# Two transformer blocks on one core: operands on lines of 256 bytes, one joint ScalarE table, and the first block's loop written out

### What does this kernel compute?

```python
def first_block(x, norm_g, w_in, ..., w_out, final_g):
    for layer in range(DEPTH):
        h = rms_norm(x, norm_g[layer])
        p = h @ w_in[layer]
        ...
        x = x + jnp.concatenate([a, b], axis=-1) @ w_out[layer]
    return rms_norm(x, final_g)

def second_block(x, c, ...):
    for l in range(DEPTH):
        shift, scale, gate = _adaln(c, ada_w[l, 0], ada_b[l, 0])
        h = _rmsnorm(x, norm_g[l, 0]) * (1.0 + scale) + shift
        if l % 2 == 0:
            p = h @ ab_w_in[j]
            ...
            mix = jnp.concatenate([y_a, y_b], axis=-1) @ ab_w_out[j]
        else:
            p = h @ cd_w_in[j]
            ...
            mix = jnp.concatenate([y_c, y_d], axis=-1) @ cd_w_out[j]
        x = x + gate * mix
        shift, scale, gate = _adaln(c, ada_w[l, 1], ada_b[l, 1])
        h = _rmsnorm(x, norm_g[l, 1]) * (1.0 + scale) + shift
        x = x + gate * _conv_ffn(h, ffn_w_up[l], ffn_conv_w[l], ffn_conv_b[l], ffn_w_down[l])
    return _rmsnorm(x, final_g)
```

### What does the change do?

All tensors that TensorE reads as split weights or activations in the large products (`stock` with `h` and `head` in it, the pairs, `out_parts`, `ff`) start at a multiple of 256 bytes. The loads of ScalarE's Ln table, which were caused by a dummy activation, become an explicit load of a set that has Ln and Exp. The sum of squares is issued in two halves, after the first and the second group of the first tile's products in place of before the fourth. The shares of the shift are computed by GpSimd at the end of `project_out`, behind its fold, in place of in the stage behind; the weight loads no longer wait for it. The head's remainder is computed earlier on VectorE. The loop over the first block's layers is written out, with names and addresses by layer.

```diff
+LINE = 256
+LN_EXP = "natural_log_exp_and_others"
 class Ahead:
+    def shares(self, pool, shift, place):
+        nc, m = self.nc, self.m
+        shift = shift.rearrange("p (k o) -> p k o", o=1).to_broadcast([P, KD, P])
+        nc.gpsimd.tensor_tensor(place, m.first[:, 0], shift, ALU.mult).then_inc(self.shared, 1)
+        for n, half in enumerate((4, 2, 1)):
+            pool.wait_ge(self.shared, n + 1)
+            to = place[:, 0:half] if half > 1 else m.share[:].rearrange("p (k w) -> p k w", k=1)
+            nc.gpsimd.tensor_tensor(to, place[:, 0:half], place[:, half:2 * half], ALU.add).then_inc(self.shared, 1)
     def table(self, act):
-        self.nc.scalar.activation(self.junk[:], self.m.eps[:], ACT.Ln).then_inc(self.tabled, 1)
+        self.nc.scalar.preload_act_table_set(LN_EXP)
...
 class NormedHalves (first_products):
         for k in range(KD):
-            if k == 3:
-                if self.pair:
-                    self.sum(pe, 6, 1, 0)
-                    self.sum(pe, 7, 0, 1)
-                else:
-                    self.sum(pe, 7)
+            if k == 1:
+                self.gathered(pe, 6 if self.pair else 7, 1 if self.pair else 0)
+            if k == 2:
+                self.whole(pe, 6 if self.pair else 7, 1 if self.pair else 0, 0)
+            if k == 4 and self.pair:
+                self.gathered(pe, 7, 0)
+                self.whole(pe, 7, 0, 1)
...
             if k == 3 and self.shift is not None:
-                pe.wait_ge(self.multiplied, 4)
-                nc.tensor.matmul(m.ps[:, 5, 0:1], m.acc[:, 0, 0:P], m.ones[:, 0:1], start=True, stop=True,
+                nc.tensor.matmul(m.ps[:, 5, 0:1], m.share[:], m.ones[:, 0:1], start=True, stop=True,
...
 def project_out(...):
-            pair = two_halves(c.enter_context(nc.sbuf_tensor(f"{name}_pair", [P, 2, 2, kt, P], F32R)))
+            pair = two_halves(c.enter_context(nc.sbuf_tensor(f"{name}_pair", [P, 2, 2, kt, P], F32R, align_bytes=LINE)))
...
             @block.gpsimd
             def _(pool):
                 ahead.fold(pool)
+                if gain is not None:
+                    pool.wait_ge(following, 16)
+                    if not whole:
+                        pool.wait_ge(finished, 2)
+                    elif two is not None:
+                        pool.wait_ge(finished, two.steps)
+                    ahead.shares(pool, shift, place)
...
-                    if t == KD - 1:
+                    if t == KD:
                         ahead.table(act)
-                    if t == KD and gain is not None:
-                        act.wait_ge(following, 16)
-                        ahead.head_upper(act)
+                        if gain is not None:
+                            act.wait_ge(following, 16)
+                            ahead.head_upper(act)
...
 def first_block(nc, m, a):
-    with nc.Fori(0, DEPTH) as layer:
+    for layer in range(DEPTH):
...
-                        gain=m.gain_next, two=NextGain(nc, m, layer))
+                        gain=m.gain_next, shift=m.modf[:, 0, 0:8], two=NextGain(nc, m, layer))
...
 def program(...):
-        m.stock_at = -(-nc.sbuf_base // 32) * 32
-        stock = sb("stock", [P, STOCK])
+        m.stock_at = -(-nc.sbuf_base // LINE) * LINE
+        c.enter_context(nc.sbuf_tensor("stock", [P, STOCK], F32, align_bytes=LINE))
...
 the stages behind a norm (project, ffn, fourier_and_conformer):
-                ring.load(sp, split, w, 8, spared=norm.multiplied)
+                ring.load(sp, split, w, 8)
...
-                norm.shares(pool)
```

More of the change, by code:

```diff
@@ L117, in square, with gathered, whole @@
                 .then_inc(self.squared, 1)
-    def sum(self, pe, bank, chain=0, n=0):
-        self.nc.tensor.matmul(self.m.ps[:, bank], self.m.ones[:], self.m.acc[:, chain], start=True, stop=False)
+    def gathered(self, pe, bank, chain=0):
+        self.nc.tensor.matmul(self.m.ps[:, bank], self.m.ones[:], self.m.acc[:, chain], start=True, stop=False,
+                              skip_group_check=True)
+    def whole(self, pe, bank, chain=0, n=0):
         pe.wait_ge(self.squared, n + 1)
-        self.nc.tensor.matmul(self.m.ps[:, bank], self.m.ones[:], self.sq[:, chain], start=False, stop=True)\
+        self.nc.tensor.matmul(self.m.ps[:, bank], self.m.ones[:], self.sq[:, chain], start=False, stop=True,
+                              skip_group_check=True)\
             .then_inc(self.summed, 1)
@@ L151, in _ @@
             def _(pe):
-                norm.sum(pe, 6)
+                norm.gathered(pe, 6)
+                norm.whole(pe, 6)
             @block.scalar
@@ L179, in __init__ @@
         self.sq = c.enter_context(nc.sbuf_tensor(f"{name}_sq", [P, 2, self.chains, T], F32))
-        self.junk = c.enter_context(nc.sbuf_tensor(f"{name}_junk", [P, 1], F32))
-        self.squared, self.freed, self.high, self.low, self.head_high, self.head_low, self.tabled = (
-            sem("t_" + x) for x in ("squared", "freed", "high", "low", "head_high", "head_low", "tabled"))
+        self.squared, self.freed, self.high, self.low, self.head_high, self.head_low, self.shared = (
+            sem("t_" + x) for x in ("squared", "freed", "high", "low", "head_high", "head_low", "shared"))
     def square(self, act, k):
@@ L236, in at, with load @@
         return self.slots[t % len(self.slots)]
-    def load(self, sp, split, w, tiles, first=0, spared=None):
+    def load(self, sp, split, w, tiles, first=0):
         n = len(self.slots)
@@ L242, in load @@
                 sp.wait_ge(split, t - n + 1 - self.ready)
-            elif t >= n and spared is not None:
-                sp.wait_ge(spared, 1)
             sp.dma_start(self.at(t), w(t)).then_inc(self.loaded[t % n], 16)
@@ L280, in open @@
             sem("n_" + x) for x in ("high", "low", "read", "scaled", "rounded", "left", "fixed"))
[L281 to L295, removed]
+        self.shifted, self.biased = (sem("n_" + x) for x in ("shifted", "biased"))
     def prepare(self, act, beside):
@@ L489, in project_in @@
 def project_in(nc, m, layer, gains, norm):
-    with stage(nc, "pin") as sem, ExitStack() as c:
-        raw = c.enter_context(nc.sbuf_tensor("pin_raw", [P, KD, P], F32))
+    with stage(nc, f"pin{layer}") as sem, ExitStack() as c:
+        raw = c.enter_context(nc.sbuf_tensor(f"pin_raw{layer}", [P, KD, P], F32))
         ring = Ring([m.first[:, 0], m.first[:, 1], raw[:]], sem, 2, 1)
-        pair = [m.head] + two_halves(c.enter_context(nc.sbuf_tensor("pin_pair", [P, 2, 2, KD, P], F32R)))
-        root = c.enter_context(nc.sbuf_tensor("pin_root", [P, T], F32))
+        pair = [m.head] + two_halves(c.enter_context(nc.sbuf_tensor(f"pin_pair{layer}", [P, 2, 2, KD, P], F32R, align_bytes=LINE)))
+        root = c.enter_context(nc.sbuf_tensor(f"pin_root{layer}", [P, T], F32))
         tables_in = sem("tables_in")
-        tmp = c.enter_context(nc.sbuf_tensor("pin_swap", [P, T], F32))
-        vt = c.enter_context(nc.sbuf_tensor("pin_vt", [P, 2, T + 2 * HALF], F32))
+        tmp = c.enter_context(nc.sbuf_tensor(f"pin_swap{layer}", [P, T], F32))
+        vt = c.enter_context(nc.sbuf_tensor(f"pin_vt{layer}", [P, 2, T + 2 * HALF], F32))
         zeroed = sem("zeroed")
@@ L738, in dilated_attention @@
     scale = DH ** -0.5
-    with stage(nc, "dil") as sem, ExitStack() as c:
-        pt = c.enter_context(nc.sbuf_tensor("dil_pt", [P, 4, T], F32))
+    with stage(nc, f"dil{layer}") as sem, ExitStack() as c:
+        pt = c.enter_context(nc.sbuf_tensor(f"dil_pt{layer}", [P, 4, T], F32))
         m.rowtmp = pt[0:8]
-        m.rowsecond = c.enter_context(nc.sbuf_tensor("dil_second", [8, T], BF16))
-        m.negmax = c.enter_context(nc.sbuf_tensor("dil_negmax", [96, T], BF16))
-        m.negmax_c = c.enter_context(nc.sbuf_tensor("dil_negmax_c", [96, T], BF16))
+        m.rowsecond = c.enter_context(nc.sbuf_tensor(f"dil_second{layer}", [8, T], BF16))
+        m.negmax = c.enter_context(nc.sbuf_tensor(f"dil_negmax{layer}", [96, T], BF16))
+        m.negmax_c = c.enter_context(nc.sbuf_tensor(f"dil_negmax_c{layer}", [96, T], BF16))
         zeroed, masked, picked = sem("zeroed"), sem("masked"), sem("picked")
[L746 to L749, removed]
+        m.sel = c.enter_context(nc.sbuf_tensor(f"sel{layer}", [96, HEADS, P], BF16))
+        mx = c.enter_context(nc.sbuf_tensor(f"dil_mx{layer}", [P, GROUPS, TT, HEADS], F32))
+        rec = c.enter_context(nc.sbuf_tensor(f"dil_rec{layer}", [P, T], F32))
+        both = c.enter_context(nc.sbuf_tensor(f"dil_both{layer}", [P, 2, T], F32))
         scored, reduced, rowed, split = sem("scored"), sem("reduced"), sem("rowed"), sem("split")
@@ L995, in mla_attention @@
     nq, nkv = QL // P, KL // P
-    with stage(nc, "mla") as sem, ExitStack() as c:
+    with stage(nc, f"mla{layer}") as sem, ExitStack() as c:
         def sb(name, shape, dt=F32):
-            return c.enter_context(nc.sbuf_tensor("mla_" + name, shape, dt))
```

(43 more changed lines are left out.)

32 lines of the change are left out of this document (16 added, 16 removed).

### Where does the old version spend its time?

One profiled execution on the slowest core, in us unless ns is written; L12 is line 12 of the kernel. 1 busy time (PEld: TensorE's weight loads), 2 busy tenths in 40 slices (PEclk: granted clock), 3 DMA queues, 4 the chain that ended last, 5 costly groups with the idle time before them and its releaser, 6 DMA issues. The chain is left out here.

```text
span 2716.4 us, 43937 instructions
## 1 busy us (share of the span) xinstructions
PE 2533.1 (93%) x18596; PEld 1990.4 (73%) x18620; DVE 1560.7 (57%) x2233; ACT 975.8 (36%) x1454; POOL 319.5 (12%) x254
## 2 busy tenths in 40 slices
PE   6999999989999999999879897899989998999898
PEld 4888766668887666788658785688878766788786
DVE  5375378743653787555546566754455696654422
ACT  5223225542222245543544233433322423433321
POOL 1000030110000301200532220200003101100011
PEclk9999999999999999999889998999999998999999
DMA  4332223223332231222100003323334212223231
GB/s 148 94 93 93 95 94 136 70 90 95 98 94 95 94 136 65 80 100 85 64 6 4 3 4 125 116 94 98 117 142 179 65 54 70 86 93 97 93 110 49
DMA packets 56998, 239.45 MB, mean 88 GB/s; under 512 B 6560, under 2 KB 7328, under 8 KB 48224
## 3 DMA queue, kind: packets, MB, share of 16 engines
q1 hardware_dynamic: 56800, 236.61, 25.1%
HBM read 232.39 MB, written 4.19 MB: 87 GB/s over the span
## 5 line engine op out<-in xcount | busy, mean ns | idle before, releaser
L467 PE MATMUL banks<-h,head 128*128 128x512 f32 x1776 | 416.1, 390 | 0.0
L467 PEld LDWEIGHTS banks<-h,head 128*128 128x128 f32 x1776 | 332.9, 188 | 69.7
L467 PE MATMUL banks<-h,pin_pair 128*128 128x512 f32 x1488 | 354.3, 396 | 0.0
L467 PEld LDWEIGHTS banks<-h,pin_pair 128*128 128x128 f32 x1488 | 278.0, 188 | 66.8
L467 PE MATMUL banks<-h,ff_pair 128*128 128x512 f32 x1296 | 306.8, 395 | 0.0
L467 PEld LDWEIGHTS banks<-h,ff_pair 128*128 128x128 f32 x1296 | 243.4, 188 | 58.7
L3077 DVE TENSOR_TENSOR ff<-ff_c,ff 128x512 fp32r<-128x512 f32 x44 | 30.5, 692 | 212.9 <-ACT ff L3065 211.5
L454 DVE TENSOR_TENSOR head<-first,head 128x1024 fp32r<-128x1024 f32 x74 | 90.5, 1222 | 104.9 <-ACT head L447 104.9
L467 PE MATMUL banks<-h,pab_pair 128*128 128x512 f32 x504 | 116.2, 389 | 0.0
L447 ACT ACTIVATE head<-first 128x1024 fp32r<-128x1024 f32 x74 | 78.1, 1055 | 92.5 <-PE banks L467 92.5
L467 PEld LDWEIGHTS banks<-h,pab_pair 128*128 128x128 f32 x504 | 94.5, 188 | 19.6
(11 more groups left out here) (582 smaller groups left out, 4916.1 us busy)
## 6 DMA issues: line engine op xcount, KB each, us to landing
first<-in_w_in SPq DMA_DIRECT2D x64, 512.0 KB, 3.5
first<-in_ffn_up SPq DMA_DIRECT2D x56, 512.0 KB, 3.7
dn_raw<-in_ffn_down SPq DMA_DIRECT2D x16, 1408.0 KB, 6.7
dil_ring<-in_ada_w SPq DMA_DIRECT2D x20, 1024.0 KB, 7.0
pin_raw<-in_w_in SPq DMA_DIRECT2D x32, 512.0 KB, 3.5
ff_raw<-in_ffn_up SPq DMA_DIRECT2D x28, 512.0 KB, 3.6
mla_ada_ring<-in_ada_w SPq DMA_DIRECT2D x12, 1024.0 KB, 9.7
first<-in_ab_in SPq DMA_DIRECT2D x22, 512.0 KB, 3.5
```

The lines of the kernel that those rows point to most:

```text
L467: mm = nc.tensor.matmul(bank, w(a, k), x(b, k), start=k == 0 and i == 0, stop=k == kt - 1 and i == 2)
```

### How fast was the old version?

| what | value |
|---|---|
| time, median of 3 runs | 2718.95 us (2718.83 to 2721.77) |
| the profiled execution: time, span | 2718.22 us, 2716.4 us |
| mean granted TensorE clock | 0.97 |
| TensorE busy | 2533.1 us, 93% of the span |
| VectorE, ScalarE, GpSimd busy | 57%, 36%, 12% |
| products of L467 from h with pin_pair, ff_pair | 1488, 1296; mean 396 and 395 ns |
| products of L467 from h with head, pab_pair, cd_pair | 1776, 504, 144; mean 390, 389, 389 ns |
| products of the down projection from ff with dn_half | 704 in L478, L482, L485 |
| table loads of ScalarE in L131 | 8, of 1283 ns |
| TensorE's waits in L411 and L415 | 13.7 us in all |

### What was expected?

TensorE, busy for 93% of the span, was taken to set the end. The terms summed as 2719 - 23 - 11 - 4 + 19.5 = 2700 us; the forecast given was 2699 us, range 2687 to 2709.

### Did it help?

| | before | after |
|---|---|---|
| time, median | 2719.97 us (2718.83 to 2721.77, 4 runs) | 2679.29 us (2678.44 to 2681.70, 4 runs) |
| the profiled execution's span | 2716.4 us | 2676.7 us |
| mean granted TensorE clock | 0.97 | 0.972 |
| TensorE busy | 2533.1 us | 2510.3 us |

The account below looks back on a forecast made before the run.

Parts of the forecast that it names:

- the pace of the large products: TensorE's 128x512 products: with all starts on lines of 256 bytes, 3,690 products run 6.3 ns faster each, 23 us less.
- other table loads give 2 us: Table loads other than the one between Ln and Exp at a norm's start: 2 us less.
- GpSimd's late sums: Share sums behind the fold lengthen out1's second pass by 4.6 us, oab and ocd by 3.2 us, each plus 2.5 us.
- The start of a norm: TensorE's 13.7 us of waits in L411 and L415: no table load between Ln and Exp, earlier sum, 11 us less.
- 1 us net at the end of the first layer: Out1's first pass: the share sum takes the place of the loop's own 4.80 us gap, costing 1 us net.
- The loop: The entry of the loop over the first block's layers: 2 us less.

### Why was the prediction wrong?

The main cause of the 40.7 us is the pace of the large products: with weights and activations started alike and nothing else changed, the kernel took 24.5 us less. The prediction found this in the trace and sized it nearly right. The change as a whole gave twice what was forecast (40.7 us less in place of 20), because three gains were too small or missing in the sum and one loss was too large. Most of the miss lies in two steps: "other table loads give 2 us" (9.5 us measured), and the cost of GpSimd's late sums at three ends of stages, 18.5 us forecast against 11 to 12.5 us measured.

**The pace of the products: right.** The prediction said that 128x512 products whose weights start 32 bytes off the activations take 6.5 ns more each, and put 23 us on lining them up. With the kernel before changed in the starts alone, the time was 2695.2 us, 24.5 us less (20 to 29 us by the interval), and 48 products with pin_pair took 11.04 us in place of 11.35 us. It is the difference that counts: in the changed kernel with chosen starts (2700.3 us), 48 products with weights and activations both 32 bytes behind a line of 256 took 11.04 us, and with pairs 64, 96 and 128 bytes off the activations 11.36, 11.40 and 11.32 us.

**Tables outside the norms: missed, 9.5 us against 2.** The step "other table loads give 2 us" failed; it named no row, and did not ask what ends the mixers' stages. In the kernel before, ScalarE alternates Ln and Exp in the two mixers behind pab (hgrn and rwkv_finish) and loads a table of 1283 ns each time, while VectorE waited 4.51 and 4.99 us for the results of Exp at the two stages' ends. The change has a load of the joint table by hand in each of them, which the diff above leaves out. The changed kernel without these two loads took 2688.8 us, against 2679.3 us, and the stretch from pab's first L467 product to oab 550.8 us against 538.7 us. The number of table loads in the whole kernel fell from 43 to 31; nine of these twelve were in norms and three in the mixers. The Trainium skill states in "ScalarE: Activation LUTs", section "Table sets: the hidden batching unit", that Ln followed by Exp needs one load when the set that has both is active; the traces agree. The same page, section "What ACT_TABLE_LOAD costs", gives about 1283 ns for the load, which the traces have too, and about 1380 ns more for a drain, 2.66 us in all. In the kernel without the two loads Ln ended at 1368.80 us, the load took 1.28 us and Exp started at 1370.11 us, 1.31 us in all, which decides for this kernel.

**The start of a norm: right in kind, too small.** The prediction took 11 us off the 13.7 us for which TensorE waits in the second and third tile's products, for the table load between Ln and Exp and the earlier sum. These waits fell by 8.8 us, to 4.9 us. What it left out is the clock behind them. In the kernel before, at the start behind ocd, the granted clock of 2329.0 to 2333.0 us, right behind waits of 1.27 and 0.80 us, was 0.64 (1.00 is 2.4 GHz and 0.50 is 1.2 GHz), and four products took 1.91 us:

```profile
2330.19 1.22 PE L415 MATMUL banks<-h,ff_pair 128*128 128x512 f32 x2 [0.80 <-DVE h L367]
2331.21 1.91 PE L411 MATMUL banks<-h,ff_pair 128*128 128x512 f32 x4
```

Behind like waits in the starts of pab and cd the clock was 0.68 (1120 to 1125 us) and 0.62 (2138 to 2142 us); in the other three starts it stayed at 1.00. In the changed kernel the second and third tile's products ran at 1.00 in those three as well. The six starts went from 143.3 to 131.7 us. With the clock that the late sums cost there (3.2 us, below) taken out and 1.2 us for the products' pace (four of the six stretches, 48 products at 6.4 ns each) taken off, that is 13.6 us; the last norm went from 13.7 to 12.6 us. So the term was worth about 15 us. The part of the table and that of the earlier sum were not run apart.

**The order of the loads: not in the sum.** The change moves the 1 MB pieces of the modulations behind later weight tiles, in lines that the diff above leaves out. The prediction has no term for it, though the trace before had TensorE waiting 3.13 us for a weight tile in oab. With the old order put back into the changed kernel the wait returned (2.96 us) and the time was 2682.6 us, 3.3 us more.

**The late share sum: right in kind, too large.** GpSimd adds up what the norm's shift gives to the first tile, now at the end of the stage ahead. The prediction said that these four instructions, behind the fold of the squares, would hold the ends of three stages (out1's second pass, oab and ocd) for 4.6, 3.2 and 3.2 us, and put 2.5 us of slow clock on each, 18.5 us in all, with 1 us net at the end of the first layer. TensorE's gaps at the three ends grew by 2.96, 4.12 and 2.18 us, 9.3 us in place of 11. From the first's start to the last's end the four instructions took 4.6 us in out1 and 5.0 us in oab and ocd, not 5.7, and the next stage started 0.5 us after them and not 0.94 us, as it had behind TensorE's last product. In oab the fold itself ended 1.1 us behind TensorE's last product (1711.47 against 1710.34 us), so the hold was longer than read off ocd. The clock was sized by one start in the loop, 4.21 against 2.32 us for nine products, which is 1.9 us and not 2.5; and in oab nothing was added, as the granted clock behind its gap of 2.53 us was already 0.57 before. By the stretches behind them, with and without the late sums, the slow clock cost 1.6 us at pab, nothing behind oab and 1.7 us behind ocd: 3.2 us in place of 7.5. So the three ends cost about 12.5 us by the traces. By the runs it is 10.7 us: 2672.5 us with the first layer's sum alone left out, 2661.8 us with all four late sums left out.

**The loop: its gain was hidden.** The prediction gave the entry 2 us; the start of the first products moved from 21.73 to 21.60 us. At the end of the first pass the gap of 4.80 us became one of 4.32 us, held by a share sum that nobody reads there. With that sum left out the gap was 0.94 us and the time 2672.5 us, 6.8 us less. So the late sum took back most of what writing out the loop had gained at this place. With all four late sums left out the time was 2661.8 us: they cost 17.5 us of the changed kernel.

The sum again, forecast and measured: pace -23 and -24.5, norm starts -11 and about -15, other tables -2 and -9.5, loads 0 and -3.3, loop's entry -2 and -0.1, share sums with the loop's end +19.5 and about +12. The second column gives -40.4 us, where the kernel showed -40.7. That it comes so close is in part luck: the norm's and the share sums' entries come from stretches of single traces, in which the first start alone, with the same code, took 21.0 to 22.5 us, and the interval of the pace alone is 20 to 29 us.

### What carries over to other kernels?

Compare the time per product of equal shapes across their operands, and then their start addresses: a difference of 32 to 128 bytes between weights and activations cost 3% of TensorE's pace here, at no change of any instruction. Count table loads by the stage whose end waits for them, not by their total. Before work moves to the tail of a stage, add its time behind the last thing it depends on and compare that with TensorE's end; and leave it out where nobody reads the result. A wait in the middle of a stage can cost the clock behind it as well; look at the granted clock there, and not only at the wait.

### What did the runs show of the hardware?

With float32r operands of 128x128 and 128x512, products run at one every 227 ns (5.44 us for 24 starts, 10.88 us for 48) when the start addresses of weights and activations agree modulo 256 bytes, and at 233 ns when they differ by 32, 64, 96 or 128 bytes. Whether they lie on a line of 256 made no difference: bytes of weights and activations behind such a line were 224 and 224, 192 and 192, 0 and 0 in the kernel before (by the order and sizes of its tensors), and 32 and 32 with chosen starts, and all run at 227 ns. The weight loads show 188 ns in both cases, so they don't tell. Differences that are not multiples of 32 were not tried, and why the difference costs 6 ns stays open.

Gaps of 2.46, 2.53, 3.12, 3.13, 4.32, 4.80 and 6.65 us before a stage's first products were followed by a granted clock of 0.50 to 0.65 over the next 4 us, gaps of 0.94, 0.97 and 1.36 us by 1.00. The Trainium skill states in "TensorE: Matmul & The Clock Gate", section "What's actually happening", that activity releases the engine to 2.4 GHz and that its default is half of it; these rows agree. One row does not tell: behind the 21.6 us without products at the kernel's start, three products took 1.62 us as behind the long gaps, but the granted clock of these 4 us is recorded as 1.00.
